# Seven-product form for the first two units of weights behind five norms of a three-block network

**Profile.** How to read it: one execution, slowest core, us unless ns; L and a number is a source line. 1 busy time by engine, 2 the same in 40 slices (tenths; PEclk the granted TensorE clock), 3 DMA queues, 4 the chain that set the end, 5 groups by cost and what they waited for, 6 DMA issues and landing times.

```text
span 1991.6 us, 40682 instructions
## 1 busy us (share of the span) xinstructions
PE 1974.8 (99%) x17430; PEld 1885.5 (95%) x17430; DVE 1134.8 (57%) x1979; ACT 418.3 (21%) x896; POOL 1141.3 (57%) x868
## 2 busy tenths in 40 slices
PE   9999999999999999999999999999999999999998
PEld 8998898999999999978889999999999999999998
DVE  7866164666437772528765567527761463556742
ACT  1353022233203000143322200011001321220011
POOL 1720132688876888100005488877887777548884
PEclk9999999999999999999999999999999999999999
DMA  7463443444444444523004344444444544434441
GB/s 305 157 182 143 150 174 137 169 170 167 168 157 166 170 169 168 196 89 128 4 25 148 116 168 168 167 166 169 170 170 169 199 161 148 149 127 170 169 169 66
DMA packets 44508, 306.93 MB, mean 154 GB/s; under 512 B 5368, under 2 KB 5624, under 8 KB 8624
## 3 DMA queue, kind: packets, MB, share of 16 engines
q1 hardware_dynamic: 40896, 290.20, 41.1%
q0 software_dynamic: 2144, 7.58, 1.4%
q10 hardware_dynamic: 1296, 6.62, 0.8%
HBM read 301.75 MB, written 2.62 MB: 153 GB/s over the span
## 4 chain that ended last, share of the span: by engine, by line
PE 96%; DVE 1%; DMA 1%; issue 0%; ACT 0%; SPq 0%; DVEq 0%
PE ps L711 66%; PE ps L256 12%; PE ps L318 5%; PE ps L276 3%; DMA sb_ring<-stream 1%; PE ps L2017 1%; PE ps L336 1%; PE ps L291 1%; PE ps L2676 1%; PE ps L2668 1%; PE ps L2662 1%; PE ps L1992 1%; PE ps L468 0%; PE ps L1083 0%; PE ps L2684 0%
## 5 line engine op out<-in xcount | busy, mean ns | idle before, releaser
L711 PE MATMUL ps<-sb_work,sb_ring 128*128 128x128 f32 x4128 | 496.2, 275 | 0.3 <-DVE sb_work L2318 0.3
L711 PEld LDWEIGHTS ps<-sb_work,sb_ring 128*128 128x128 f32 x4128 | 478.2, 192 | 1.0 <-issue 0.5
L658 POOL TENSOR_TENSOR sb_table<-sb_ring 128x512 f32<-128x512 f32 x137 | 176.8, 1290 | 273.1 <-PE ps L711 180.9
L711 PE MATMUL ps<-sb_work,sb_table 128*128 128x128 f32 x2336 | 295.9, 275 | 0.1
L661 POOL TENSOR_TENSOR sb_ring<-sb_ring 128x512 f32<-128x512 f32 x212 | 292.4, 1379 | 0.0
L711 PEld LDWEIGHTS ps<-sb_work,sb_table 128*128 128x128 f32 x2336 | 278.0, 192 | 0.2 <-DVE sb_work L866 0.2
L658 POOL TENSOR_TENSOR sb_pad<-sb_ring 128x512 f32<-128x512 f32 x66 | 85.2, 1292 | 201.5 <-issue 95.4
L711 PE MATMUL ps<-sb_xn,sb_ring 128*128 128x128 f32 x1600 | 195.1, 275 | 0.0
L660 POOL TENSOR_TENSOR sb_table<-sb_table,sb_ring 128x512 f32<-128x512 f32 x137 | 188.9, 1379 | 10.7
L711 PEld LDWEIGHTS ps<-sb_xn,sb_ring 128*128 128x128 f32 x1600 | 187.5, 192 | 0.6
L663 POOL TENSOR_TENSOR sb_table<-sb_ring,sb_table 128x512 f32<-128x512 f32 x137 | 184.2, 1344 | 0.0
(11 more groups left out here) (503 smaller groups left out, 3128.7 us busy)
## 6 DMA issues: line engine op xcount, KB each, us to landing
sb_ring<-stream SPq DMA_DIRECT2D x274, 1024.0 KB, 4.8
sb_table<-decay ACTq DMA_DIRECT2D x2, 768.0 KB, 20.3
bias_rows<-sb_relg POOLq DMA_DIRECT2D x1, 1536.0 KB, 35.4
sb_con<-consts ACTq DMA_DIRECT2D x1, 1216.0 KB, 10.1
sb_table<-lora POOLq DMA_DIRECT2D x1, 1152.0 KB, 6.4
sb_h<-x SPq DMA_DIRECT2D x4, 256.0 KB, 5.0
sb_ring<-stream SPq DMA_DIRECT2D x4, 256.0 KB, 5.2
sb_work<-gates ACTq DMA_DIRECT2D x1, 1024.0 KB, 14.7
```

The source lines that it names most:

```text
L658: v.tensor_tensor(s[0], a[1][0], a[1][1], ALU.add).then_inc(S["fw_ready"], 1)
L711: ins = mm(c.ps[:, 5, 0:P] if apart else fast_bank(c, g, b)[:, i * P:i * P + P], *(sides[::-1] if token_major else sides), start=first and ...
```

**Old kernel.**

| | before |
|---|---|
| time, median of 3 runs (lowest to highest) | 1994.35 us (1993.26 to 1995.11) |
| profiled execution: time, span | 1993.57 us, 1991.6 us |
| PE busy | 1974.8 us (99%), 17430 records |
| DVE busy | 1134.8 us (57%), 1979 |
| ACT busy | 418.3 us (21%), 896 |
| POOL busy | 1141.3 us (57%), 868 |
| chain that ended last, by engine | PE 96%, DVE 1%, DMA 1% |
| mean granted TensorE clock | 0.999 of full speed |

**Task.**

```python
def rms_norm_3(x, g):
    x32 = x.astype(jnp.float32)
    y = x32 * lax.rsqrt(jnp.mean(x32 * x32, axis=-1, keepdims=True) + RMS_EPS)
    return (y * g.astype(jnp.float32)).astype(x.dtype)

def swiglu_ffn(h, w_in, w_out):
    gate, up = jnp.split(h @ w_in, 2, axis=-1)
    return (jax.nn.silu(gate) * up) @ w_out
...
    for i in range(DEPTH_3):
        x = x + 0.5 * swiglu_ffn(rms_norm_3(x, ffn1_norm[i]), ffn1_w_in[i], ffn1_w_out[i])
        h = rms_norm_3(x, mix_norm[i])
...
            y = gmlp_chunk_mix(h, gmlp_w_uv[j], gmlp_v_norm[j], gmlp_w_s[j], gmlp_b_s[j], gmlp_w_o[j])
        x = x + y
        x = x + memory_cross_attention(rms_norm_3(x, xattn_norm[i]), mem_k, mem_v,
                                       xattn_wq[i], xattn_wo[i])
        x = x + 0.5 * swiglu_ffn(rms_norm_3(x, ffn2_norm[i]), ffn2_w_in[i], ffn2_w_out[i])
    return rms_norm_3(x, final_norm)
```

**Change tried.** At five norm borders (the second feed-forward of layer 0, the first of layer 1, the chunk mixer, the attention of layer 1 and its second feed-forward) the first two units take the seven-product form too. `border_units` runs 12 products of each unit on the unspread `xg`, three per pair of blocks and unit in turn, then the sum of squares, then the other 16 products of each unit. `border_spread` makes the sums of inputs, pair by pair, in the buffer `mem`, which is idle by then. `first_out` puts the products together and multiplies by the reciprocal root. GpSimd prepares the ten units in the order of use. In `fast_residual` VectorE's addition of a pair's squares now stands ahead of the next pair's sum at every norm. At the first units behind a border some waits are taken later or are dropped, and two more copies of a first product per border fall to ScalarE (`border_copies`).

```diff
@@ -294,10 +294,62 @@
                 mm.then_inc(c.S[f"unit_done{(n + u) % UNITS}"], 1)
 
 
+def border_units(c, pe, name, k):
+
+
+    S, mm = c.S, c.nc.tensor.matmul
+    n0, q0 = PLAN[name]
+    z, g = FAST_Z[name + "_in"], FAST_G[name + "_in"]
+    v = 8 * GAINED.index(k)
+    xt = c.mem[:, :, :].rearrange("p a b -> p (a b)").rearrange("p (s k t) -> p s k t", s=4, k=4)
+    weights = [c.ring[:, (n0 + u) % UNITS, :].rearrange("p (k j i n) -> p k j i n", k=4, j=2, i=2) for u in range(2)]
+    sums = [prep_tile(c, z + u) for u in range(2)]
+    for u in range(2):
+        c.wait_loaded(pe, n0 + u)
+        pe.wait_ge(S["fw_ready"], 4 * (z + u) + 4)
+    for b in range(BANKS):
+        c.wait_read(pe, q0 - BANKS + b)
+    for b in range(4):
+        pe.wait_ge(S["xg_ready"], v + 2 * b + 2)
+        for u in range(2):
+            w, s = weights[u], sums[u]
+            bank = fast_bank(c, g + u, 0)
+            mm(bank[:, 0:P], w[:, b, 0, 0, :], c.xg[:, 2 * b, 0:P], start=b == 0, stop=b == 3, skip_group_check=True)
+            mm(bank[:, P:2 * P], w[:, b, 1, 0, :], c.xg[:, 2 * b + 1, 0:P], start=False, stop=b == 3,
+               skip_group_check=True)
+            mm(bank[:, 3 * P:4 * P], s[2][:, b, :], c.xg[:, 2 * b + 1, P:T], start=False, stop=b == 3,
+               skip_group_check=True)
+    rms_tensor(c, pe, NK[k])
+    for u in range(2):
+        w, s = weights[u], sums[u]
+        banks = [fast_bank(c, g + u, i) for i in range(2)]
+        for part in (range(3), range(3, 4)):
+            for b in part:
+                if u == 0:
+                    pe.wait_ge(S["xg_spread"], 12 * BORDERS.index(name) + 3 * b + 3)
+                ins = mm(banks[0][:, 2 * P:3 * P], s[1][:, b, :], xt[:, 2, b, :], start=False, stop=b == 3,
+                         skip_group_check=True)
+            if b == 3:
+                ins.then_inc(S["fast_bank0"], 1)
+            for b in part:
+                mm(banks[1][:, 0:P], s[0][:, b, :], xt[:, 0, b, :], start=b == 0, stop=b == 3, skip_group_check=True)
+            for b in part:
+                mm(banks[1][:, P:2 * P], w[:, b, 0, 1, :], xt[:, 1, b, :], start=False, stop=b == 3,
+                   skip_group_check=True)
+            for b in part:
+                ins = mm(banks[1][:, 2 * P:3 * P], w[:, b, 1, 1, :], xt[:, 3, b, :], start=False, stop=b == 3,
+                         skip_group_check=True)
+        ins.then_inc(S[f"unit_done{(n0 + u) % UNITS}"], 1)
+    pe.wait_ge(S["xn_ready"], 8 * NK[k] + 8)
+
+
 def norm_units(c, pe, name, k):
 
 
     n0, q0 = PLAN[name]
+    if name in BORDERS:
+        border_units(c, pe, name, k)
+        return
     if name == "l0_ffn1":
         pe.wait_ge(c.S["fast_read"], FAST_G["mem_v"] + 2)
     first_unit(c, pe, n0, q0, c.xg, c.S["xg_ready"], 8 * GAINED.index(k))
...
@@ -534,6 +586,34 @@
            q0 + u)
 
 
+def border_spread(c, dve, name, k, b):
+
+    S, v = c.S, c.nc.vector
+    count = 12 * BORDERS.index(name) + 3 * b
+    x = c.xg[:, 2 * b:2 * b + 2, :].rearrange("p j (h t) -> p j h t", h=2)
+    xt = c.mem[:, :, :].rearrange("p a b -> p (a b)").rearrange("p (s k t) -> p s k t", s=4, k=4)[:, :, b, :]
+    dve.wait_ge(S["xg_ready"], 8 * GAINED.index(k) + 2 * b + 2)
+    v.tensor_tensor(xt[:, 0:2], x[:, :, 1, :], x[:, 0, :, :], ALU.subtract).then_inc(S["xg_spread"], 1)
+    dve.wait_ge(S["xg_spread"], count + 1)
+    v.tensor_tensor(xt[:, 2], x[:, 1, 1, :], xt[:, 0], ALU.subtract).then_inc(S["xg_spread"], 1)
+    dve.wait_ge(S["xg_spread"], count + 2)
+    v.tensor_tensor(xt[:, 3], x[:, 1, 0, :], xt[:, 2], ALU.subtract).then_inc(S["xg_spread"], 1)
+
+
+def first_out(c, dve, name, u, out, ch):
+
+    if name not in BORDERS:
+        rescaled(c, dve, name, u, out)
+        return
+    n0, q0 = PLAN[name]
+    g = FAST_G[name + "_in"] + u
+    flat = out.rearrange("p m t -> p (m t)")
+    fast_sum(c, dve, g, flat, lambda: c.wait_done(dve, n0 + u), ch)
+    dve.wait_ge(c.S["fast_read"], g + 1)
+    rstd = c.rstd[:, 0:T].rearrange("p (a t) -> p a t", a=1).to_broadcast([P, 2, T])
+    c.read(c.nc.vector.tensor_tensor(out, out, rstd, ALU.mult), q0 + u)
+
+
...
@@ -563,7 +643,9 @@
 
 
 FAST = ["b2_ffn", "l0_ffn1", "l0_ffn2", "l1_ffn1", "l1_ffn2"]
-FAST_ORDER = ["b1_fast", "b2_in", "mem_k", "b2_ffn", "mem_v", "l0_ffn1", "l0_x", "l0_ffn2", "l1_ffn1", "gm", "l1_x", "l1_ffn2"]
+BORDERS = ["l0_ffn2", "l1_ffn1", "gm_u", "l1_xq", "l1_ffn2"]
+FAST_ORDER = ["b1_fast", "b2_in", "mem_k", "b2_ffn", "mem_v", "l0_ffn1", "l0_x", "l0_ffn2_in", "l0_ffn2",
+              "l1_ffn1_in", "l1_ffn1", "gm_u_in", "gm", "l1_xq_in", "l1_x", "l1_ffn2_in", "l1_ffn2"]
 PREPS = 3
 
 
...
@@ -737,16 +834,24 @@
     g = FAST_G[name]
 
     def free(g):
-        if g >= 2:
+        if g >= 2 and not (name in BORDERS and g == FAST_G[name]):
             pe.wait_ge(S["fast_read"], g - 1)
 
     for u in range(plain, 2 * FFI):
         z = FAST_Z[name] + u - plain
-        pe.wait_ge(S["fw_ready"], 4 * z + 4)
+        c.wait_loaded(pe, n0 + u)
+        if name not in BORDERS or u != plain + 1:
+            pe.wait_ge(S["fw_ready"], 4 * z + 4)
         free(g)
+
+        def operands():
+            if u == plain:
+                pe.wait_ge(S["spread"], spread_count(f) + 4)
+            pe.wait_ge(S["fw_ready"], 4 * z + 4)
+
         fast_products(c, pe, n0 + u, z, range(4),
                       lambda k, j, t: x[:, 2 * k + j, t * P:t * P + P], lambda k, m: xt[:, m, k, :],
-                      g, True, True, (lambda: pe.wait_ge(S["spread"], spread_count(f) + 4)) if u == plain else None)\
+                      g, True, True, operands)\
             .then_inc(S[f"unit_done{(n0 + u) % UNITS}"], 1)
         g += 1
 
...
@@ -920,24 +1033,28 @@
         else:
             c.wait_done(dve, PLAN[name][0] + 3 * FFI - 1)
 
-    end = AFTER[name] in ("l0_mix", "final")
     for b in range(4):
         out = c.t1[:, b % 2, :]
-        if b and end:
+        if b:
             add_squares(c, dve, NK[AFTER[name]], b - 1)
+            if AFTER[name] in BORDER_OF:
+                border_spread(c, dve, BORDER_OF[AFTER[name]], AFTER[name], b - 1)
         fast_sum(c, dve, g + b, out, lambda: complete(b), ch)
         dve.wait_ge(S["fast_read"], g + b + 1)
         c.nc.vector.scalar_tensor_tensor(
             out=c.h[:, 2 * b:2 * b + 2, :], in0=out.rearrange("p (m t) -> p m t", m=2),
             scalar=scale, in1=c.h[:, 2 * b:2 * b + 2, :], op0=ALU.mult, op1=ALU.add)\
             .then_inc(S["h_ready"], 1)
-        if b and not end:
-            add_squares(c, dve, NK[AFTER[name]], b - 1)
     if AFTER[name] == "final":
         dve.wait_ge(S["h_ready"], 4 * r + 4)
         gain_blocks(c, 3, NORM_GAIN["final"], c.h)
     else:
         add_squares(c, dve, NK[AFTER[name]], 3)
+    if AFTER[name] in BORDER_OF:
+        border_spread(c, dve, BORDER_OF[AFTER[name]], AFTER[name], 3)
+
+
+BORDER_OF = {{"gm_u": "l1_mix", "l0_xq": "l0_x", "l1_xq": "l1_x"}.get(name, name): name for name in BORDERS}
 
 
 
...
@@ -3268,10 +3398,15 @@
             prepare_weights(c, pool, "l0_x", slice(0, 2))
             pool.wait_ge(S["spread"], x_count(0) + 4)
             prepare_weights(c, pool, "l0_x", slice(2, None))
+            prepare_weights(c, pool, "l0_ffn2_in")
             prepare_weights(c, pool, "l0_ffn2")
+            prepare_weights(c, pool, "l1_ffn1_in")
             prepare_weights(c, pool, "l1_ffn1")
+            prepare_weights(c, pool, "gm_u_in")
             prepare_weights(c, pool, "gm")
+            prepare_weights(c, pool, "l1_xq_in")
             prepare_weights(c, pool, "l1_x")
+            prepare_weights(c, pool, "l1_ffn2_in")
             prepare_weights(c, pool, "l1_ffn2")
 
 
```

More of the change, by code:

```diff
@@ L585, in fast_counts @@
             start, units, outs = PLAN["gm_v"][0], 22, 18
+        elif name[-3:] == "_in":
+            start, units, outs = PLAN[name[:-3]][0], 2, 2
         elif name in ("l0_x", "l1_x"):
@@ L673, in fast_base, with border_of @@
         return 2 * (g % 2)
+    name = border_of(g)
+    if name:
+        return (PLAN[name][1] + 2 * parity(g)) % BANKS
     return 4 + 2 * parity(g)
 def parity(g):
-    return (g - FAST_G["l0_ffn1"]) % 2 if g >= FAST_G["l0_ffn1"] else g % 2
+    if g < FAST_G["l0_ffn1"]:
+        return g % 2
+    return (g - max(first for first in FAST_G.values() if first <= g)) % 2
+def border_of(g):
+    for name in BORDERS:
+        if 0 <= g - FAST_G[name + "_in"] < 2:
+            return name
+    return None
 def fast_bank(c, g, b):
@@ L786, in copy_first, with border_copies @@
     c.nc.scalar.activation(first_product(c, g), fast_bank(c, g, 0)[:, 0:P], ACT.Copy).then_inc(c.S["fast_p1"], 1)
+def border_copies(c, act, name):
+    if name in BORDERS:
+        for u in range(2):
+            copy_first(c, act, FAST_G[name + "_in"] + u)
 def fast_scalar(c, act, name, f):
@@ L799, in fast_scalar @@
         if i == 0:
+            border_copies(c, act, name)
             c.wait_read(act, q0)
@@ L878, in fast_vector @@
         if i == 0:
```

(28 more changed lines are left out.)

**Forecast.** TensorE was taken to bound the kernel (96% of the span): 1994.35 us less 6.6 us of work saved plus 2.0 us given back made 1989.75 us, predicted as 1989.7 us, 8 times in 10 between 1987.5 and 1993.0 us.

**Outcome.** Run time went up by 2.4%.

| | before | changed |
|---|---|---|
| time, median | 1994.35 us | 2041.84 us (2040.17 to 2047.44) |
| ratio, 95% interval | 1 | 1.0245 (1.0234 to 1.0257) |
| profiled execution: time, span | 1993.57, 1991.6 us | 2047.44, 2045.6 us |
| PE busy | 1974.8 us (99%) | 1987.1 us (97%) |
| DVE busy | 1134.8 us (57%) | 1242.4 us (61%) |

What follows compares the result with a forecast made beforehand.

Steps and rivals of the forecast that it cites:

- The work saved: At each of five borders, two plain units of 6.91 us become seven-product units of 6.25 us: 1.32 us saved, 6.6 us over five.
- GpSimd has room for ten more preparations: GpSimd idles 1.18 us between units; ten more preparations fit, with about 1 us to spare for the second border unit.
- What shrinking slacks give back: At the five borders, shrinking slacks return some of the gain: taken as 0.4 us a border, 2 us in all.
- The spread's slack: At a border, the normed input's last spread ended 0.6 us ahead of the matmuls reading it; GpSimd now works there, unpriced.
- The strongest way to the other side: GpSimd and VectorE slow each other; gains, spread and second unit's weights each 1 us late: about 2002.7 us; chance of slower 0.08.
- The first half's gains: Border units' first half: its last six products need gains at 4.5 us, 18 products cover 4.0 us: up to 0.5 us late.

**Why the prediction was wrong.**

Predicted were 1989.7 us, between 1987.5 and 1993.0; measured were 2041.84 us. The cause is that a VectorE operation with two operands in SBUF that begins while GpSimd makes an addition ends only after that addition: a spread of the normed input took 1.64 to 1.75 us instead of 0.69 us. The change gives GpSimd ten more preparations and lets them, and the ones behind them, run in just the stretch in which VectorE works on the norm and TensorE has no other work. With these additions cut to one column, and all else done, the kernel took 1987.03 us; with the products' second operand in PSUM, the products alone were no longer held up.

- **The work saved (6.6 us over five borders) was right.** With the additions cut the time was 7.1 us below the 1994.16 us of before on the same chip, and TensorE was busy for 1967.6 us instead of 1974.8 us. That GpSimd has room for ten more preparations held too: no wait of TensorE was for GpSimd itself.
- **What shrinking slacks give back, 0.4 us a border and 2 us in all, is the step that failed.** In its profiled execution, whose span is 54.0 us longer than before (2045.6 against 1991.6 us), the changed kernel waits 41.3 us at the five borders, 8 us a border. Nearly all the rest is slower matmuls: with the additions cut the same 17670 records of TensorE took 1967.6 us at a mean granted clock of 0.999, in the changed kernel 1987.1 us at 0.989, 19.5 us more. Together 41.3 + 19.5 us, less the 7.2 us of busy time saved, make 53.6 of the 54.0 us. So the waits were paid again in clock, 2.3 us behind the 4.63 us wait alone, and the prediction had no term for that.
- **The spread's slack was misread.** The prediction let the last spread of the normed input end 0.6 us ahead of the matmuls that read it, as before. It did so because GpSimd was idle there for 10.6 us, having no preparation for plain units. I saw that GpSimd "now works in that stretch" and gave it no price. At the border behind the feed-forward the eight products went from 2.98 to 6.0 us and the four spreads from 0.69 to 1.64 to 1.75 us each; behind the attentions GpSimd began later and only the spreads were held up. The kernel before, given useless additions there, took 2036.42 us.
- **The strongest way to the other side named the mechanism and mis-sized it.** It had GpSimd and VectorE slow each other, and took each of three things as 1 us late, 3 us a border and 2002.7 us. The last spread alone was up to 4.6 us late and the gains behind an attention 5.7 us.
- **The first half's gains (up to 0.5 us late) held at some borders only.** Behind a feed-forward or the mixer TensorE did not wait for them. Behind an attention the twelve spreads stood between the residual's steps, and at the first such border eight of them were held up, at 1.08 to 1.50 us each, and the gains came 5.72 us late. With the border units' own additions cut alone the kernel took 2026.20 us, and this wait was gone.
- **The price stood in the trace of before, in rows that the prediction does not use:** VectorE's groups in its feed-forward stretch from 1142 to 1336 us (line, form, count | busy, mean ns):

```profile
L898 DVE TENSOR_TENSOR sb_work<-sb_work 128x128 f32<-128x128 f32 x11 | 12.7, 1156 | 0.4
...
L843 DVE TENSOR_TENSOR sb_t<-ps,sb_t 128x128 f32<-128x128 f32 x13 | 3.8, 292 | 0.4
```

Both are 128x128 operations; the one with two SBUF operands takes 1156 ns in the mean of a stretch in which GpSimd mostly works, the one with an operand in PSUM 292 ns. The first takes as little where GpSimd is idle, as the timeline of before shows behind the border:

```profile
1355.00 0.29 DVE L898 TENSOR_TENSOR sb_work<-sb_work 128x128 f32<-128x128 f32 x1
```

At 1.2 us each, an estimate from these rows, the eight products and four spreads come to 14.4 us, against 5.7 us before; measured were 12.6 us. A forecast of slower could have been made from that.

The Trainium skill, "SBUF — State Buffer", section "Who interferes with whom", states that a VectorE instruction with two SBUF inputs contends with a GpSimd instruction that reads SBUF, and that one with at most one SBUF input, outside the two-port modes, does not. The runs agree: the same products took 6.0 us with the root in SBUF and 2.81 us with it in PSUM, beside a working GpSimd.

**What to carry to other kernels.**

An idle stretch of GpSimd beside VectorE's critical chain can be worth more than the work that would fill it: before giving GpSimd more, list VectorE's operations in that stretch with two SBUF operands, and price each at what is left of the running GpSimd instruction and its own time behind that (up to 1.75 us here, for 0.69 us alone). Where both must run, put off GpSimd until the chain is through (2019.18 us against 2041.84 us) or put one operand in PSUM (2034.34 us). Neither alone was enough here, with 1994.35 us before; so look for what waits next, which here was the activation behind the chain.

**What the runs showed that was not expected.**

A subtraction of one column took 1.19 us beside GpSimd, against 0.16 us alone, so cutting the size of such an operation hardly helps. What decides is whether an addition is running when the operation begins. At the changed kernel's border behind the feed-forward the first addition of GpSimd's next preparation began at 1362.92; the five products that began by then took 0.42 to 0.43 us each, and the three that began later 1.48 to 1.49 us. One of these three in the timeline, with the addition that held it up:

```profile
1362.92 1.51 POOL L742 TENSOR_TENSOR sb_pad<-sb_ring 128x512 f32<-128x512 f32 x1 [3.68 <-PE ps L340]
1363.22 1.49 DVE L567 TENSOR_TENSOR sb_xn<-sb_work,sb_rstd 128x256 f32<-128x256 f32 x1
```

And a wait of TensorE can be paid twice: behind waits of 4.63 and 5.72 us the granted clock was 0.59 and 0.54 over the next 5.7 and 6.6 us. It also fell behind shorter ones: in the run with the next preparation put off it was 0.50 over the 5.9 us behind a wait of 3.30 us, and the next 16 records took 3.75 us instead of 1.95 us. Behind a wait of 2.24 us in the changed kernel it stayed at 1.00.
